# Attention values with V held still and queries streamed, two heads per column half, and the sums of the softmax spread by products

### Which function is being tuned?

```python
def block(args):          # 128 queries; there are 8 such blocks
    qb, iqb, iwb, tb = args
    logits = jnp.einsum('bqhd,bsd->bqhs', iqb, ik, preferred_element_type=jnp.float32) * IDX_DIM ** -0.5
    score = jnp.einsum('bqhs,bqh->bqs', jax.nn.relu(logits), iwb.astype(jnp.float32))
    causal = key_pos[None, :] <= tb[:, None]
    score = jnp.where(causal[None], score, -jnp.inf)
    _, sel = lax.top_k(score, topk)
    k_sel = gather(k, sel)
    v_sel = gather(v, sel)
    s = jnp.einsum('bqhd,bqkd->bqhk', qb, k_sel, preferred_element_type=jnp.float32) * HEAD_DIM ** -0.5
    valid = sel <= tb[None, :, None]
    s = jnp.where(valid[:, :, None, :], s, -jnp.inf)
    pr = jax.nn.softmax(s, axis=-1)
    return jnp.einsum('bqhk,bqkd->bqhd', pr.astype(v.dtype), v_sel)
...
    o_a = dsa_sparse_attention(q, iq, iw * IDX_HEADS ** -0.5, ka, va, ik)
    o_a = rms_norm(o_a, attn_norm_g)
```

### What was edited?

The products of two heads are issued in turn: for scores and logits, each 512 columns of the even head are followed by the same columns of the odd head. `pv` swaps the operands: V (128 keys x 64) is stationary and the 128 queries of the transposed probabilities stream; the even head writes output partitions 0 to 63 and the odd head 64 to 127, key tile by key tile in turn. The output thus has the features on partitions already, and the 24 transposes at the end go. The inverse sums are spread over the 64 partitions of each head by six products with the identity, copied by ScalarE (`SPR`), and multiplied in by VectorE. The sum of squares is made by ScalarE (`sq`) and three products with a matrix of constants (`ss`) per block; the root, its inverse and the gains (`norm`) are applied for seven blocks before the last block's attention and for the last block after it.

```diff
-ATTENTION = [("s", 0), ("s", 1), ("lg", 2), ("lg", 3), ("pt", 0), ("pt", 1), ("pv", 0), ("s", 2), ("pv", 1), ("s", 3),
-             ("lg", 4), ("lg", 5), ("pt", 2), ("pt", 3), ("pv", 2), ("s", 4), ("pv", 3), ("s", 5), ("lg", 6), ("lg", 7),
+ATTENTION = [("s", 0), ("s", 1), ("lg", 2), ("lg", 3), ("pt", 0), ("pt", 1), ("pv", 0), ("pv", 1), ("s", 2), ("s", 3),
+             ("lg", 4), ("lg", 5), ("pt", 2), ("pt", 3), ("pv", 2), ("pv", 3), ("s", 4), ("s", 5), ("lg", 6), ("lg", 7),
...
-    return {"z": KT * HALF, "lg": keys, "s": keys, "pt": keys // 4, "pv": keys, "iq": 16 * P, "q": 12 * P}.get(kind, 0)
+    return {"z": KT * HALF, "lg": keys, "s": keys, "pt": keys // 4, "pv": keys // 4, "iq": 16 * P, "q": 12 * P}.get(kind, 0)
...
-    plan += [("vt", 1, 0), ("iq", second, 0), ("q", 1, 0)]
+    plan += [("vt", 1, 0), ("iq", second, 0), ("sq", 0, 0), ("q", 1, 0), ("ss", 0, 0)]
...
-        items.append(("q", b, 0))
+        items += [("sq", before[b], 0), ("q", b, 0), ("ss", before[b], 0)]
...
-    plan += z[at:] + attention_items(last) + [("shift", i, 0) for i in range(shifted, ZW)] + [("rms", 0, 0)]
+    plan += z[at:] + [("norm", 0, 0)] + attention_items(last) + [("shift", i, 0) for i in range(shifted, ZW)]
+    plan += [("sq", last, 0), ("ss", last, 0), ("norm", 1, 0)]
...
-            def logits(L, b, h):
-                n, w, lo = (b + 1) * P, h % 2, HD * (h % 2)
-                if h == 0:
-                    e.wait_ge(narrow.free, narrow.read(L, ("iq", b)))
-                e.wait_ge(wide[w].free, wide[w].before(L, ("lg", b, h)))
+            def pair(L, what, b, h, left, right):
+
+                n = (b + 1) * P
+                for w in range(2):
+                    e.wait_ge(wide[w].free, wide[w].before(L, (what, b, h + w)))
                 for c in range(0, n, HALF):
                     c1 = min(n, c + HALF)
-                    mm = e.matmul(WIDE[w][:, c:c1], IQ[lo:lo + HD, h // 2, :], IK2[lo:lo + HD, c:c1],
-                                  start=True, stop=True)
+                    for w in range(2):
+                        lo = HD * w
+                        mm = e.matmul(WIDE[w][:, c:c1], left[lo:lo + HD, h // 2, :], right[lo:lo + HD, c:c1],
+                                      start=True, stop=True)
+                        if c1 == n:
+                            mm.then_inc(wide[w].full, 1)
+
+            def transposed(L, b, h):
+                n, w = (b + 1) * P, h % 2
+                e.wait_ge(wide[w].free, wide[w].before(L, ("pt", b, h)))
+                e.wait_ge(probs_ready, L * (NB * NH) + (ATT_AT[b] * NH + h + 1))
+                for kt in range(b + 1):
+                    mm = e.transpose(WIDE[w][:, kt * P:(kt + 1) * P], PB[:, w, kt * P:(kt + 1) * P], ident)
                 mm.then_inc(wide[w].full, 1)
 
-            def attention(L, what, b, h):
-                n, w, lo = (b + 1) * P, h % 2, HD * (h % 2)
-                if what == "s":
-                    if h == 0:
-                        e.wait_ge(narrow.free, narrow.read(L, ("q", b)))
-                    e.wait_ge(wide[w].free, wide[w].before(L, (what, b, h)))
-                    for c in range(0, n, HALF):
-                        c1 = min(n, c + HALF)
-                        mm = e.matmul(WIDE[w][:, c:c1], QT[lo:lo + HD, h // 2, :], A3[lo:lo + HD, 2, c:c1],
-                                      start=True, stop=True)
-                    mm.then_inc(wide[w].full, 1)
-                elif what == "pt":
-                    e.wait_ge(wide[w].free, wide[w].before(L, (what, b, h)))
-                    e.wait_ge(probs_ready, L * (NB * NH) + (ATT_AT[b] * NH + h + 1))
-                    for kt in range(b + 1):
-                        mm = e.transpose(WIDE[w][:, kt * P:(kt + 1) * P], PB[:, w, kt * P:(kt + 1) * P], ident)
-                    mm.then_inc(wide[w].full, 1)
-                else:
-                    if h == 0:
-                        e.wait_ge(narrow.free, narrow.before(L, ("pv", b)))
-                    e.wait_ge(wide[w].free, wide[w].read(L, ("pt", b, h)))
-                    for kt in range(b + 1):
-                        mm = e.matmul(NARROW[0][:, h * HD:(h + 1) * HD], PT[:, w, kt, :], VT[:, kt, 0:HD],
-                                      start=kt == 0, stop=kt == b)
-                    mm.then_inc(pv_done, 1)
-
+            def values_of_pair(L, b, h):
+                if h == 0:
+                    e.wait_ge(narrow.free, narrow.before(L, ("pv", b)))
+                for w in range(2):
+                    e.wait_ge(wide[w].free, wide[w].read(L, ("pt", b, h + w)))
+                for kt in range(b + 1):
+                    for w in range(2):
+                        mm = e.matmul(NARROW[0][HD * w:HD * (w + 1), h // 2 * P:(h // 2 + 1) * P], VT[:, kt, 0:HD],
+                                      PT[:, w, kt, :], start=kt == 0, stop=kt == b)
+                        if kt == b:
+                            mm.then_inc(pv_done, 1)
+
+            def spread_sums(L, b):
+
+                e.wait_ge(inverse_sums, L * NB + (ATT_AT[b] + 1))
+                for h in range(NH):
+                    mm = e.matmul(NARROW[1][HD * (h % 2):HD * (h % 2) + HD, h // 2 * P:(h // 2 + 1) * P],
+                                  SI[:, b, h:h + 1].broadcast_to([P, HD]), ident, start=True, stop=True)
+                mm.then_inc(sums_spread, 1)
+
+            def sum_squares(L, b):
+
+                e.wait_ge(narrow.free, narrow.before(L, ("ss", b)))
+                e.wait_ge(squared, L * NB + (ATT_AT[b] + 1))
+                for p in range(3):
+                    mm = e.matmul(NARROW[0][:, 0:P], mean_ones, SQT[:, p, :], start=p == 0, stop=p == 2)
+                mm.then_inc(narrow.full, 1)
...
-                    elif kind == "rms":
-                        e.wait_ge(par_landed, L * 16 + 16)
-                        e.wait_ge(sumsq_ready, L + 1)
-                        e.activation(SD[:, :], SS[:, :], ACT.Sqrt, bias=RMS_EPS, scale=1.0 / (NH * HD))\
-                         .then_inc(rms_std, 1)
-                        for c in range(3):
-                            w = c % 2
-                            e.wait_ge(wide[w].full, wide[w].written(L, ("o", c)))
-                            e.activation(A3[:, c, :], WIDE[w][:, :], ACT.Copy, scale=par_col("ag", c))\
-                             .then_inc(wide[w].free, 1)
+                    elif kind == "fin":
+                        e.wait_ge(sums_spread, L * NB + (ATT_AT[b] + 1))
+                        e.activation(SPR[:, :, :], NARROW[1][:, 0:3 * P].rearrange("p (a t) -> p a t", a=3), ACT.Copy)\
+                         .then_inc(spread_copied, 1)
+                    elif kind == "sq":
+                        e.wait_ge(narrow.free, narrow.read(L, ("pv", b)))
+                        q = slice(b * P, (b + 1) * P)
+                        e.activation(SQT[:, 0:2, :], A3[:, 0:2, q], ACT.Square)
+                        e.activation(SQT[:, 2, :], O2[:, q], ACT.Square).then_inc(squared, 1)
+                    elif kind == "ss":
+                        e.wait_ge(narrow.full, narrow.written(L, ("ss", b)))
+                        e.activation(RSD[:, b * P:(b + 1) * P], NARROW[0][:, 0:P], ACT.Copy).then_inc(narrow.free, 1)
+                    elif kind == "norm":
+                        for q in NORM_COLUMNS[b]:
+                            e.drain()
+                            e.activation(RSD[:, q], RSD[:, q], ACT.Sqrt, bias=RMS_EPS, scale=DM / (NH * HD))\
+                             .then_inc(rms_ready, 1)
...
+            def inverse(L, b):
+
+                e.wait_ge(probs_ready, L * (NB * NH) + NH * (ATT_AT[b] + 1))
+                e.reciprocal(SI[:, b, :], SM[:, b, :]).then_inc(inverse_sums, 1)
+
             def finish_attention(L, b):
 
+                e.wait_ge(spread_copied, L * NB + (ATT_AT[b] + 1))
                 e.wait_ge(pv_done, L * (NB * NH) + NH * (ATT_AT[b] + 1))
-                e.reciprocal(SI[:, b, :], SM[:, b, :])
-                e.drain()
-                e.tensor_tensor(OT[:, b, :, :], NARROW[0][:, 0:NH * HD].rearrange("p (h c) -> p h c", h=NH),
-                                SI[:, b, :].unsqueeze(2).broadcast_to([P, NH, HD]), ALU.mult).then_inc(narrow.free, 1)
-                e.drain()
-                o = OT[:, b, :, :].rearrange("p h c -> p (h c)")
-                e.tensor_tensor_reduce(out=T2[:, 0:3, :].rearrange("p a t -> p (a t)"), in0=o, in1=o, scale=1.0,
-                                       scalar=0.0, op0=ALU.mult, op1=ALU.add, accum_out=SS[:, b:b + 1])
-                e.drain()
+                q = slice(b * P, (b + 1) * P)
+                e.tensor_tensor(A3[:, 0:2, q], NARROW[0][:, 0:2 * P].rearrange("p (a t) -> p a t", a=2), SPR[:, 0:2, :],
+                                ALU.mult)
+                e.tensor_tensor(O2[:, q], NARROW[0][:, 2 * P:3 * P], SPR[:, 2, :], ALU.mult).then_inc(narrow.free, 1)
+
+            def normalise(L, g):
+
+                if g == 0:
```

(68 more changed lines are left out.)

### What did one profiled run look like?

One profiled execution on the slowest core, in us unless ns is written; L12 is line 12 of the kernel. 1 busy time (PEld: TensorE's weight loads), 2 busy tenths in 40 slices (PEclk: granted clock), 3 DMA queues, 4 the chain that ended last, 5 costly groups with the idle time before them and its releaser, 6 DMA issues.

```text
span 4063.7 us, 60832 instructions
## 1 busy us (share of the span) xinstructions
PE 3667.1 (90%) x23288; PEld 2636.0 (65%) x23288; DVE 1864.7 (46%) x3137; ACT 950.9 (23%) x1681; POOL 978.4 (24%) x844
## 2 busy tenths in 40 slices
PE   7889888798899999999988898877989999999997
PEld 3444445488657888888734444456867578888884
DVE  4388887443351222222326888864442512222224
ACT  2121211344221222111121112114431212112222
POOL 1042222154211222222100421232632112222221
PEclk9877886699899999999997888857999999999998
DMA  3100000000111111111010000000001111111110
GB/s 112 33 12 11 16 11 11 17 1 1 32 47 37 47 46 47 51 46 50 33 43 24 16 11 16 16 6 13 0 1 45 38 47 47 49 44 52 46 46 42
DMA packets 38005, 128.27 MB, mean 32 GB/s; under 512 B 7264, under 2 KB 7776, under 8 KB 36960
## 3 DMA queue, kind: packets, MB, share of 16 engines
q1 hardware_dynamic: 37568, 125.29, 9.5%
q10 hardware_dynamic: 288, 1.05, 0.1%
HBM read 120.04 MB, written 5.24 MB: 31 GB/s over the span
## 4 chain that ended last, share of the span: by engine, by line
PE 56%; issue 30%; POOLq 6%; DVE 2%; POOL 2%; ACT 1%; DVEq 1%; DMA 1%; ACTq 0%; SPq 0%
PE bank L982 13%; PE bank L983 13%; PE bank L984 13%; PE bank L707 3%; PE wide L575 2%; PE wide L580 1%; PE bank L652 1%; PE wide L707 1%; PE bank L675 1%; PE wide L638 1%; POOLq L1416 1%; PE bank L871 1%; POOLq L1286 1%; POOLq L1327 1%; PE bank L930 1%
## 5 line engine op out<-in xcount | busy, mean ns | idle before, releaser
L1415 POOL TENSOR_TENSOR WL<-WR,WH 128x1024 fp32r<-128x1024 f32 x160 | 388.8, 2430 | 1496.6 <-ACT WH L1229 1495.9
L605 PE MATMUL bank<-X,WR 128*128 128x512 f32 x1152 | 568.3, 651 | 20.9 <-ACT X L1043 9.9
L982 PE MATMUL bank<-XH,WH 128*128 128x512 f32 x1280 | 517.5, 404 | 19.5 <-DVE XL L1461 10.0
L984 PE MATMUL bank<-XH,WL 128*128 128x512 f32 x1280 | 501.6, 392 | 0.0
L983 PE MATMUL bank<-XL,WH 128*128 128x512 f32 x1280 | 501.6, 392 | 0.0
L605 PEld LDWEIGHTS bank<-X,WR 128*128 128x128 f32 x1152 | 236.8, 211 | 327.4 <-issue 296.5
L1801 DVE TENSOR_TENSOR Y<-Y,bank 128x512 f32<-128x512 f32 x256 | 176.0, 687 | 491.9 <-PE bank L984 491.9
L982 PE MATMUL bank<-HH,WH 128*128 128x512 f32 x1024 | 400.3, 391 | 0.0
L983 PE MATMUL bank<-HL,WH 128*128 128x512 f32 x1024 | 398.7, 389 | 0.0
L984 PE MATMUL bank<-HH,WL 128*128 128x512 f32 x1024 | 398.5, 389 | 0.0
L1788 DVE TENSOR_TENSOR RB<-RB 128x512 f32<-128x512 f32 x128 | 88.6, 692 | 561.3 <-ACT RB L1255 561.3
(11 more groups left out here) (265 smaller groups left out, 5342.9 us busy)
## 6 DMA issues: line engine op xcount, KB each, us to landing
WR<-in_w SPq DMA_DIRECT2D x128, 512.0 KB, 3.5
WR<-in_w_in SPq DMA_DIRECT2D x36, 512.0 KB, 3.5
WR<-in_w_out SPq DMA_DIRECT2D x16, 512.0 KB, 3.5
WR<-in_w_gate SPq DMA_DIRECT2D x16, 512.0 KB, 5.9
Y<-in_xT SPq DMA_DIRECT2D x2, 2048.0 KB, 13.5
out_T<-X SPq DMA_DIRECT2D x1, 4096.0 KB, 11.1
UQ<-in_w_uq SPq DMA_DIRECT2D x2, 1024.0 KB, 7.4
PE_IN<-in_pT SPq DMA_DIRECT2D x2, 1024.0 KB, 4.9
```

Of the source, the lines that this page charges most:

```text
L605: mm = e.matmul(BK_[hf], WR[:, i % RING, kt, :], X[:, kt, hs(hf)], start=kt == 0, stop=kt == KT - 1)
L982: e.matmul(BK_[b], WH[:, s, w, :], high[:, kt, q], start=kt == 0, stop=False)
L984: mm = e.matmul(BK_[b], WL[:, s, w, :], high[:, kt, q], start=False, stop=kt == kts - 1)
L1415: e.tensor_tensor(WL[:, s, :, :], WR[:, i % RING, :, :], WH[:, s, :, :].bitcast(F32), ALU.subtract)
```

### How long did it take before?

| | before |
|---|---|
| median of 3 runs | 4060.84 us (4057.0 to 4062.63) |
| the profiled execution, its own time | 4065.51 us |
| span of its profile | 4063.7 us |
| PE busy | 3667.1 us (90%), mean granted clock 0.908 |
| DVE busy | 1864.7 us (46%) |
| ACT busy | 950.9 us (23%) |
| POOL busy | 978.4 us (24%) |

### Faster or slower?

Slower: a run takes 2.1% more time than it did.

| | before | after |
|---|---|---|
| median | 4060.49 us (4057.0 to 4062.63, 4 runs) | 4146.97 us (4135.69 to 4148.58, 4 runs) |
| ratio | 1 | 1.0208, 95% interval 1.0195 to 1.022 |
| span of the profile | 4063.7 us | 4133.5 us |
| PE busy | 3667.1 us | 3500.5 us |
| DVE busy | 1864.7 us | 1877.7 us |

The kernel became 86 us slower by the medians, although TensorE has 167 us less to do. The profiled execution of the changed kernel was its fastest (4135.69 us), so the two profiles show 70 of the 86 us. Those lie in the attention stage of the two layers. In the first layer the first product after it (squares of the keys, in both kernels the same 10.40 us group) starts at 767.61 us before and at 805.10 us after, 37.5 us later.

The account below looks back on a forecast made before the run. It took VectorE to limit most of the attention and TensorE the last stretch. Savings of 18 and 12 to 15 us, tail 5 shorter, chains 5 longer, made some 33 us a layer, 65 in all: 3995 us, range 3945 to 4045.

Parts of the forecast that it names:

- The products with V would shrink from 78.2 to about 29 us a layer: Attention on TensorE: 432 value-product records at 68 ns, the price of existing similar products, instead of 181 ns; 49 us less.
- V stationary would gain time: Attention's value products with V as stationary side: 49 us less TensorE work a layer, and the final 24 transposes (4.9 us) go.
- Scores and logits in turn would save 15 to 30 us of TensorE's time: Attention on TensorE: scores and logits of two heads issued in turn may overlap, 15 to 30 us gained for both kinds.
- A quarter of the saving would reach the time where VectorE limits: Attention stretches before the last one: VectorE limits, so a quarter of TensorE's saving counts, some 12 to 15 us.
- In block 7's attention each pair of heads would be 6 us shorter: Last attention stretch, where TensorE sets the pace: three pairs of heads, each some 6 us shorter, about 18 us off directly.
- The new products for sums and squares would take 12 us of TensorE a layer and their chains 5 us of time: Attention: 72 small products, about 12 us a layer; chains TensorE to ScalarE to VectorE per block, about 5 us longer.
- The tail would be 5 us shorter: End of each layer's attention: the tail about 5 us shorter; the final 24 transposes and the waiting before them go.
- The way to the other side: Attention: granted clock falls to 0.53 in more of it, projections slow, new chains land on VectorE; 4085 us; slower had 0.07.

### Why was the prediction wrong?

The forecast was 3995 us, some 65 us faster; the kernel took 4147 us, 86 us slower, so the direction was wrong. **The main cause of the outcome is that the change shortened TensorE's work where TensorE and VectorE hand work to each other, and made these hand-offs fewer, later and jointly waited for, or added new ones.** In the first layer the attention's products on TensorE (products with V, logits, scores, transposes, and the new sums) fell from 283 to 199 us of busy time, the idle time in front of them rose from 87 to 207 us, and the sum of both rose by 35 us; the attention ended 37.5 us later. Three parts of it were taken apart by runs, and none of them is most of it. V stationary itself, with the spread sums, neither gained nor lost anything that the runs can tell from nothing.

- **The pairs of logits and scores, 30 to 35 us.** The change issues the products of two heads in turn. With them alone taken back the changed kernel took 4111.7 us in place of 4147.0; with the old order in place 4094.8 in place of 4124.7. On the kernel before they alone made 4072.6 us out of 4060.8, with 150 us less busy time on TensorE. A pair can start only once VectorE has taken both maxima, and the projection of 8 to 9 us that used to lie between the two heads' logits no longer covers that wait. At one such place TensorE stood still for 11.12 us where it had been 0.69: 7.4 us until VectorE, busy with the sums of the two heads of logits before and with the search, had taken the even head's maximum, and 3.7 us more for the odd head's. VectorE then waited 4.82 us for the logits. The idle time in front of the 512- and 384-wide logits rose from 44.7 to 89.9 us a layer, and was 60.5 with the pairs alone taken back.
- **The norm in its new form, 41 us, where the old one was worth 11.** Leaving root, reciprocals and gains out made 4068.9 us of 4094.8 (pairs and order already put back), leaving the squares out as well 4053.8; the kernel before, of 4060.3 us beside it, took 4049.2 without its own norm. Before, the inverse root was one number per query on 128 partitions, 8 columns in all, at 0.20 us. Now it is spread over all partitions, 1024 columns, and its reciprocals take 1.75, 4.15 and 0.95 us, the first two ahead of the last block's maxima, with TensorE idle for 13.2 us, and for 3.2 us without root and gains. The products of the squares stand right behind the query product and need its PSUM tile, so TensorE waits 19.5 us a layer in front of them until VectorE has read it, and the projection behind them waits too.
- **Order and weights of the plan, 17 to 22 us.** The plan now puts the odd head's product with V ahead of the next scores and counts these products for less. Alone on the kernel before they made 4083.3 us of 4060.8; taken back in the changed kernel, 4124.7 of 4147.0. The value products' weight fell to a quarter, so in several blocks a projection and search rounds now fall between the scores of an even head and its odd head, which delays the odd maximum and what waits for it; the idle time in front of the 512- and 384-wide logits was 71.1 us a layer with this alone. That this is how the 17 to 22 us come about is read from the plan and this row; which places of the plan cost most was not run.

The prediction point by point:

- *The products with V would shrink from 78.2 to about 29 us a layer.* Right in kind, mis-sized: 40.1 us, since they run at either level of the clock. Where it was at 2.4 GHz, 24 records took 1.53 us, 64 ns each (a mean granted clock of 1.00 from 515 to 518 us), close to the 68 ns of the forecast; in block 7's stretch, with a mean granted clock of 0.63 and most of it at 1.2 GHz, 32 took 3.68 us, 115 ns each. The Trainium skill, TensorEngine Tiling (Array Packing), under When to Use Tiling, names this swap, with two column tiles, where the streamed operand has 64 columns. If its factor of two is taken as half the time, the estimate is 39 us, and the trace agrees (78.2 to 40.1 us).
- *V stationary would gain time.* It gained none that the runs show. With the norms left out of both kernels, V stationary with the spread sums took 4053.8 us and the old products with transposes 4049.2; the intervals of the two ratios overlap. The two products show 96.7 us of busy and idle time a layer where the old ones had 88.2: the pair waits for the copy of the second head's transposed probabilities (18.9 us a layer, 0.1 before), and the spread sums wait for VectorE's reciprocal, which stands behind search rounds in its queue (23.4 us).
- *Scores and logits in turn would save 15 to 30 us of TensorE's time.* Far more was saved: 512-wide scores fell from 47.1 to 22.9 us and 512-wide logits from 52.5 to 37.2. That this helps was wrong, for the joint wait above.
- *A quarter of the saving would reach the time where VectorE limits.* This is the step that failed. It took the two busy shares as if the engines ran side by side, and asked only how much of TensorE's saving VectorE's queue lets through; no term of the sum could be a wait that the change makes longer. The clearest test is the kernel before with the pairs alone: TensorE had 150 us less to do and the kernel took 12 us more, so none of the saving reached the time. In the changed kernel VectorE was busy for 325.86 us from 250 to 650 us (347.80 before) and TensorE for 268.80 (341.78). At 500 to 550 us VectorE's busy time fell from 45.87 to 40.54 us and TensorE's from 43.28 to 31.88, so both waited more, and when the search of block 7's keys, the last long one, was over, the changed kernel was 35 us behind (686.2 us, 651.3 before).
- *Order, weights, and root and gains of seven blocks were no terms of the sum.* The runs put order and weights at 17 to 22 us, and all of root and gains at 25.9 us.
- *In block 7's attention each pair of heads would be 6 us shorter.* Its products were 7.7 us shorter, but the pair was only 2.3 us shorter: from one transpose of an odd head to the next took 19.3 us before (682.76 to 702.06) and takes 17.0 now (700.53 to 717.54), as told below.
- *The new products for sums and squares would take 12 us of TensorE a layer and their chains 5 us of time.* The products took 22.0 us, with 37.1 us of idle time in front. Squares, their products and copies cost 7.5 us a layer (15.1 us in all), and the waits for the spread sums are a part of V stationary's balance: both terms were too small, but not what turned the sign.
- *The tail would be 5 us shorter.* It became 1.9 us shorter: from the start of the last maximum to the first product after the attention 19.5 us before (748.10 to 767.61) and 17.6 after (787.48 to 805.10). The transposes went, and copy, squares, products, root, reciprocal and gains took their place one behind another. ScalarE's load of the root's table (1.28 us) stands in that row (797.47 us), where before it ran under the last products with V (751.15 us). The root and gains of the other seven blocks, 9.6 us on VectorE ahead of the last block, were not in the sum.
- *The way to the other side would be a falling clock.* The result is on that side, by another way. From 250 to 650 us the mean granted clock was 0.83 before and 0.82 after, and over the whole of the profiled executions 0.908 and 0.912.

Block 7's attention shows in small what the pairs do. In the timeline of PE, DVE and ACT of the changed kernel, for heads 2 and 3:

```profile
703.70 3.68 PE L650 MATMUL bank<-PT,VT 128*64 128x128 f32 x32 [1.21 <-ACT PT L1088]
707.31 3.04 PE L630 MATMUL wide<-A,QT 64*128 64x512 f32 x8
710.54 1.22 DVE L1577 CUSTOM_DVE_ANT_0 PB<-wide,WK 128x1024 f32<-128x1024 f32 x1 [6.20 <-PE wide L630]
...
712.05 1.15 ACT L1082 ACTIVATE PB<-PB,NM 128x1024 f32<-128x1024 f32 x1 [8.50 <-DVE NM L1581]
713.35 1.97 PE L640 MATMUL wide<-C,PB 128*128 128x128 f32 x8 [2.99 <-ACT PB L1082]
...
716.25 1.15 ACT L1082 ACTIVATE PB<-PB,NM 128x1024 f32<-128x1024 f32 x1 [2.96 <-DVE NM L1581]
```

And of the kernel before:

```profile
687.97 3.78 PE L638 MATMUL wide<-A,QT 64*128 64x512 f32 x4
691.68 3.67 PE L652 MATMUL bank<-VT,PT 128*128 128x64 f32 x16
691.94 1.23 DVE L1552 CUSTOM_DVE_ANT_0 PB<-wide,WK 128x1024 f32<-128x1024 f32 x1 [5.00 <-PE wide L638]
...
693.45 1.15 ACT L1064 ACTIVATE PB<-PB,NM 128x1024 f32<-128x1024 f32 x1 [7.66 <-DVE NM L1556]
695.28 3.78 PE L638 MATMUL wide<-A,QT 64*128 64x512 f32 x4
698.99 1.97 PE L645 MATMUL wide<-C,PB 128*128 128x128 f32 x8
```

Before, maximum and exponential of the even head ran under the odd head's product with V and scores, so its transposes at 698.99 us found everything ready. After, both scores end together at 710.35 us and the two heads' maxima and exponentials follow with TensorE idle (2.99 us here, and 2.23 and 1.21 us in the next steps). The two heads had been a pipeline; as a pair they are one long item. The products with V and the scores of two heads had 14.3 us in this stretch (3.31, 3.60, 3.71 and 3.72 in the chain of waits) and have 6.7 now (3.68 and 2.98), and the step from pair to pair is only 2.3 us shorter.

What stays open: why the pairs cost 12 us on the kernel before and 30 us in the changed one. That the product with V, which waits for both heads as well, takes away the last filler between them fits the traces but was not run by itself. All runs with V stationary join the products with V of two heads; one that issues them head by head was not made, nor one with the squares' products behind the next projection.

### What carries over to other kernels?

- Where two engines pass work to and fro, price a change by its waits: for each product that moves, ask what its first instruction now waits for, what lay between before, and whether the other engine's item stands behind long work in its queue. Here TensorE was busy for 85% and VectorE for 87% of the time from 250 to 650 us; in engines that hand work to each other such shares are not slack and limit, but the two halves of one chain.
- Joining two heads' work makes it wait for the later of two inputs and finish at once for the next engine. Here it took 150 us from TensorE's busy time and cost 12 to 35 us. Whether it would pay with the projections moved into the new gaps was not run.
- A value that is one number per row is cheap where rows are partitions: the reciprocal of 8 columns took 0.20 us. In the transposed layout it is as wide as the data, and its reciprocals took 6.9 us a layer. So one would try to do slow operations on it before it is spread; no run here did.

### What did the runs show of the hardware that was not expected?

- VectorE's reciprocal of f32 took 952 ns for 128 columns, 1754 ns for 256 and 4146 ns for 640, 6.2 ns for each further column. A multiplication with gain and scale took 482 ns for 256 columns and 880 for 640, 1.0 ns for each further one. The Trainium skill, VectorE: DVE Perf Modes, under First, the fixed hardware budget, says that a reciprocal is an iterative division with a repeat count of 8, and the trace fits: a column cost six times what it cost the multiplication.
- Products on the lower and the upper 64 rows overlap even when they aren't issued in turn. In the kernel before, two heads of logits in a row, 8 records of 512 and 256 columns, took 1.57 us (from 310.38 us), and one head of scores of the same widths, 4 records, took 1.55 us by itself (from 498.62 us), both at a granted clock of 1.00. Where other work lay between the heads, a record of 512 columns of scores cost 654 ns (47.1 us for 72); in turn it cost 318 ns (22.9 us). Head by head but mostly back to back, in the changed kernel with pairs and order put back and the norm left out, it cost 374 ns (26.9 us).
- TensorE's busy time fell by 84 us in the first layer's attention products and its granted clock from 250 to 650 us stayed at 0.82 to 0.83 in the mean; in single windows it moved both ways (0.93 to 0.81 at 500 to 550 us, 0.73 to 0.87 at 550 to 600 us).
